# Expert items handled in pairs: one row gather for two experts, the scatter between the activation transposes

**Profiler page.** The page is one execution under the profiler, slowest core; times in us unless marked ns, Lnnn a source line. Parts: engine busy times, 40 slices in busy tenths (PEclk is TensorE's granted clock), DMA queues, the critical chain, the costliest instruction groups (busy, mean ns, idle before and its releaser), DMA issues.

```text
span 1375.1 us, 20536 instructions
## 1 busy us (share of the span) xinstructions
PE 1307.8 (95%) x8342; PEld 707.9 (51%) x8342; DVE 353.8 (26%) x843; ACT 192.1 (14%) x457; POOL 43.3 (3%) x98
## 2 busy tenths in 40 slices
PE   7999889879898999999999999999999999999998
PEld 6898777758786334333443344433334333334333
DVE  3364642341224412112121122211212211212212
ACT  2242234411231000000000000000000000000000
POOL 7100001100000000000000000000000000000000
PEclk9999988999997999999999999999999999999999
DMA  7354211119631889999999999999999999999996
GB/s 236 123 120 129 70 55 32 33 32 372 239 131 39 367 344 422 428 430 428 429 428 428 429 429 428 428 429 428 429 429 427 429 428 428 429 428 428 429 429 269
DMA packets 75833, 442.40 MB, mean 322 GB/s; under 512 B 18720, under 2 KB 49550, under 8 KB 50958
## 3 DMA queue, kind: packets, MB, share of 16 engines
q1 hardware_dynamic: 75630, 441.26, 78.5%
q0 software_dynamic: 160, 0.52, 0.1%
HBM read 440.72 MB, written 1.05 MB: 321 GB/s over the span
## 4 chain that ended last, share of the span: by engine, by line
PE 61%; DMA 32%; DVE 4%; ACT 1%; issue 1%; POOL 0%; SPq 0%; DVEq 0%; ACTq 0%
DMA sb_ring<-in_mlp_w 32%; PE ps L906 20%; PE ps L356 9%; PE ps L958 8%; PE ps L684 6%; PE ps L879 4%; PE ps L888 2%; PE ps L555 2%; PE ps L917 1%; PE ps L717 1%; PE ps L407 1%; PE ps L425 1%; DVE sb_qx L994 1%; ACT sb_ring L1478 1%; PE ps L945 0%
## 5 line engine op out<-in xcount | busy, mean ns | idle before, releaser
L906 PE MATMUL ps<-sb_ring,sb_hnT 128*64 128x512 f32 x2016 | 454.1, 598 | 10.8 <-DMA sb_ring<-in_mlp_w 10.8
L906 PEld LDWEIGHTS ps<-sb_ring,sb_hnT 128*64 128x64 f32 x2016 | 136.2, 137 | 322.8 <-issue 269.2
L958 PE MATMUL ps<-sb_ring,sb_hnT 128*64 128x512 f32 x1024 | 226.8, 595 | 0.0
L958 PEld LDWEIGHTS ps<-sb_ring,sb_hnT 128*64 128x64 f32 x1024 | 70.6, 137 | 133.4 <-issue 133.4
L1443 DVE TENSOR_SCALAR sb_wsl<-ps 128x256 f32<-128x256 f32 x64 | 26.8, 419 | 414.8 <-PE ps L906 414.8
L879 PE MATMUL ps<-sb_wsl,sb_h 128*128 128x64 f32 x1056 | 125.0, 278 | 1.2 <-DVE sb_wsl L1329 1.2
L879 PEld LDWEIGHTS ps<-sb_wsl,sb_h 128*128 128x128 f32 x1056 | 123.8, 196 | 1.3 <-DVE sb_wsl L1329 1.3
L1478 ACT ACTIVATE sb_wsl<-sb_wsl 128x256 f32<-128x256 f32 x64 | 26.6, 416 | 555.5 <-DVE sb_wsl L1443 555.5
L356 PE MATMUL ps<-sb_hnT,sb_wsl 128*128 128x256 f32 x448 | 98.8, 380 | 1.8 <-DVE sb_hnT L1008 0.9
L1478 ACT ACTIVATE sb_hnT<-ps 128x256 f32<-128x256 f32 (+1 forms) x112 | 51.0, 456 | 295.7 <-PE ps L958 212.6
L356 PEld LDWEIGHTS ps<-sb_hnT,sb_wsl 128*128 128x128 f32 x448 | 84.8, 190 | 14.2 <-DVE sb_hnT L1008 1.2
(11 more groups left out here) (344 smaller groups left out, 944.6 us busy)
## 6 DMA issues: line engine op xcount, KB each, us to landing
sb_ring<-in_mlp_w SPq DMA_DIRECT2D x190, 2048.0 KB, 22.5
sb_wsl<-in_w_in SPq DMA_DIRECT2D x10, 1024.0 KB, 5.8
sb_wsl<-in_xk_w SPq DMA_DIRECT2D x4, 1024.0 KB, 5.1
sb_wsl<-in_xv_w SPq DMA_DIRECT2D x4, 1024.0 KB, 5.1
sb_wsl<-in_xq_w SPq DMA_DIRECT2D x4, 1024.0 KB, 10.1
sb_wsl<-in_xo_w SPq DMA_DIRECT2D x4, 1024.0 KB, 5.1
sb_wsl<-in_w_in SPq DMA_DIRECT2D x8, 256.0 KB, 4.3
sb_wsl<-in_w_out SPq DMA_DIRECT2D x8, 256.0 KB, 4.1
```

Of the source, the lines that this page charges most:

```text
L906: mm = pe.matmul(psum[64 * half:64 * half + 64, 4 + n, :], xgT[:, k, :], w[:, at + 512 * half:at + 512 * half + 512], start=False, stop=k ...
L958: mm = pe.matmul(psum[64 * o2:64 * o2 + 64, 7, :], actT[:, 2 * n + m, 64 * q:64 * q + 64], ring[:, at + 512 * o2:at + 512 * o2 + 512], sta ...
```

**Old kernel.**

| what | value |
|---|---|
| time, median of 3 runs | 1375.79 us (1373.70 to 1377.25) |
| the profiled execution: its time, its span | 1376.84 us, 1375.1 us |
| PE busy | 1307.8 us (95%) |
| DVE, ACT busy | 353.8 us (26%), 192.1 us (14%) |
| DMA, mean over the span | 322 GB/s |
| weight pieces | x190, 2048 KB each |
| L879 gather matmuls 128x64 | x1056, 125.0 us busy |
| L888 scatter matmuls 64x512 | x256, 63.6 us busy (8 of them take 1.99 us) |
| granted PE clock, share of full speed | 0.80 at 425 to 430 us (PE busy 1.82 of 5 us), 0.50 at 430 to 445 us, 1.00 from 455 us on |
| L1329, one operation that makes a 128x64 part of `sel` | about 0.27 us (two take 0.53 us) |

**Reference program.**

```python
def moe_ffn(x, router_w, router_b, mlp1_w, mlp1_b, mlp2_w, mlp2_b):
    xt = x.reshape(T, D)
    logits = (xt @ router_w + router_b).astype(jnp.float32)
    top_v, top_i = lax.top_k(logits, TOP_K)
    gate = jax.nn.softmax(top_v, axis=-1)
...
    def expert_block(args):
        tok, wr, e = args
        hb = xpad[tok] @ mlp1_w[e] + mlp1_b[e]
        yb = clamped_swiglu(hb) @ mlp2_w[e] + mlp2_b[e]
        return yb * wr[:, None].astype(yb.dtype)
```

**Patch.** Rows of two items are gathered at once: `sel` and `xgT` are 128 columns wide, the gather writes two PSUM banks, and is done once for two items, after the odd item's activation transposes. The scatter moves from between the `hidden` halves to between the activation transposes, into the place of the gather; the transposes of the gated matrix move between the halves, with two buffers for `selgT`. VectorE makes four parts of `sel` for a pair and fills the slots in two operations. The loops run over pairs, and the last pair is written out behind them, without a gather.

```diff
--- before.py
+++ after.py
@@ -34,7 +34,8 @@
 SLOTS = 64
 EXTRA = (T * TOPK) // (SLOTS + 1)
 ITEMS = NE + EXTRA
-ICOLS = ITEMS + 1
+ICOLS = ITEMS + 3
+PAIR = 2 * SLOTS
 CH = 64
 PIECE = 4096
 PIECES = 24576 // PIECE
@@ -205,11 +206,13 @@
         xpt = view(hn, 512, 2, 2, P)
 
         hf = hnT[:, :, :].rearrange("p a b -> p (a b)")
-        xgT, actv, actT, yb = view(hf, 0, KD, SLOTS), view(hf, 512, 512), view(hf, 1024, 4, P), view(hf, 1536, 512)
+        xgT, actv, actT = view(hf, 0, KD, PAIR), view(hf, 1024, 512), view(hf, 1536, 4, P)
         gl, ll, sg = (view(wsl, 512 * i, 2, 256) for i in range(3))
-        selg, sel, selgT = view(wsl, 1536, TT, P), view(wsl, 1792, TT, SLOTS), view(wsl, 1920, TT, P)
-        bias1, bias2 = view(wsl, 2176, 512), view(wsl, 2688, 512)
-        gate4, gateT = view(wsl, 3200, TT, 4, NE), view(wsl, 3456, TT, P)
+        selg, sel = view(wsl, 1536, TT, P), view(wsl, 1792, TT, PAIR)
+        selgT = [view(wsl, 2048 + 256 * par, TT, P) for par in range(2)]
+        bias1, bias2 = view(wsl, 2560, 512), view(wsl, 3072, 512)
+        gate4, gateT = view(wsl, 3584, TT, 4, NE), view(wsl, 3840, TT, P)
+        yb = view(wsl, 4096, 512)
         kf = kxT[:, :, :].rearrange("p a b -> p (a b)")
         lw, le, key, pick = (view(kf, 64 * i, TT, NE) for i in range(4))
         chosen, place = view(kf, 256, TT, NE), view(kf, 320, TT, NE)
@@ -876,20 +879,20 @@
 
                 for k in range(KD):
                     for tt in range(TT):
-                        mm = pe.matmul(psum[:, 4, k * SLOTS:(k + 1) * SLOTS], h[:, tt, k * P:(k + 1) * P],
+                        mm = pe.matmul(psum[:, 4 + k // 4, k % 4 * PAIR:(k % 4 + 1) * PAIR], h[:, tt, k * P:(k + 1) * P],
                                        sel[:, tt, :], start=tt == 0, stop=tt == 1)
                 mm.then_inc(sem("gathered"), 1)
 
-            def scatter():
+            def scatter(par):
 
                 for tt in range(TT):
                     for o2 in range(2):
                         r = slice(64 * o2, 64 * o2 + 64)
-                        mm = pe.matmul(psum[:, 2 * tt + o2, :], selgT[r, tt, :], yb[r, :],
+                        mm = pe.matmul(psum[:, 2 * tt + o2, :], selgT[par][r, tt, :], yb[r, :],
                                        start=False, stop=False, skip_group_check=True)
                 mm.then_inc(sem("scattered"), 1)
 
-            def hidden(i, n, first, second):
+            def hidden(i, par, n, first, second):
 
                 for k in range(KD):
                     at = 8192 * n + 1024 * k
@@ -903,49 +906,51 @@
                             pe.wait_ge(sem(f"piece_in_{c}"), (i + 1) * 16 if first or n else i * 16)
                         w = ring
                     for half in range(2):
-                        mm = pe.matmul(psum[64 * half:64 * half + 64, 4 + n, :], xgT[:, k, :],
+                        mm = pe.matmul(psum[64 * half:64 * half + 64, 4 + n, :],
+                                       xgT[:, k, SLOTS * par:SLOTS * par + SLOTS],
                                        w[:, at + 512 * half:at + 512 * half + 512], start=False, stop=k == KD - 1)
                     if 1024 * (k + 1) % PIECE == 0:
                         mm.then_inc(sem("piece_used"), 1)
 
-            def item(i, first=False, second=False):
-                pe.wait_ge(sem("slots_in"), i + 1)
+            def item(j, par, first=False, second=False, last=False):
+                i = j * 2 + par
+                pe.wait_ge(sem("slots_in"), j * 2 + 2)
                 pe.wait_ge(sem("hot"), i + 1)
                 pe.wait_ge(sem("swiglu"), i * 2 + 1)
                 for g in range(4):
                     n, half, r = g // 2, g % 2, slice(NE * g, NE * g + NE)
                     pe.matmul(psum[64 * half:64 * half + 64, 4 + n, :], hot[r, :], bias1[r, :], start=True, stop=False)
-                hidden(i, 0, first, second)
+                hidden(i, par, 0, first, second)
+                pe.wait_ge(sem("gated"), i + 1)
+                pe.wait_ge(sem("y_out"), i + 1)
+                for tt in range(TT):
+                    mm = pe.transpose(psum[:, 7, tt * P:(tt + 1) * P], selg[:, tt, :], ident[:, :])
+                mm.then_inc(sem("gated_turned"), 1)
                 if first:
                     pe.wait_ge(sem("gate_spread"), 1)
                     for tt in range(TT):
                         mm = pe.transpose(psum[:, 6, tt * P:(tt + 1) * P],
                                           gate4[:, tt, :, :].rearrange("p a b -> p (a b)"), ident[:, :])
                     mm.then_inc(sem("gate_turned"), 1)
-                else:
-                    pe.wait_ge(sem("y_out"), i + 1)
-                    scatter()
-                hidden(i, 1, first, second)
-                pe.wait_ge(sem("gated"), i + 1)
-                for tt in range(TT):
-                    mm = pe.transpose(psum[:, 7, tt * P:(tt + 1) * P], selg[:, tt, :], ident[:, :])
-                mm.then_inc(sem("gated_turned"), 1)
+                hidden(i, par, 1, first, second)
                 if first:
-
                     pe.wait_ge(sem("gate_taken"), 1)
-                    for g in range(4):
-                        r = slice(NE * g, NE * g + NE)
-                        pe.matmul(psum[:, g, :], gateT[r, g // 2, :], bias2[r, :], start=True, stop=False,
-                                  skip_group_check=True)
-                pe.wait_ge(sem("selected"), i + 2)
                 for n in range(2):
                     pe.wait_ge(sem("swiglu"), i * 2 + 2 + n)
                     pe.wait_ge(sem("act_out"), i * 2 + 1 + n)
                     for m in (2 * n, 2 * n + 1):
                         mm = pe.transpose(psum[:, 6, m * P:(m + 1) * P], actv[:, m * P:(m + 1) * P], ident[:, :])
                     mm.then_inc(sem("act_turned"), 1)
-                    if n == 0:
-                        gather()
+                    if n == 0 and first:
+                        for g in range(4):
+                            r = slice(NE * g, NE * g + NE)
+                            pe.matmul(psum[:, g, :], gateT[r, g // 2, :], bias2[r, :], start=True, stop=False,
+                                      skip_group_check=True)
+                    elif n == 0:
+                        scatter(1 - par)
+                if par and not last:
+                    pe.wait_ge(sem("selected"), j + 2)
+                    gather()
                 pe.wait_ge(sem("selgT"), i + 1)
                 for n in range(2):
                     pe.wait_ge(sem("act_out"), i * 2 + 2 + n)
@@ -965,14 +970,17 @@
             pe.wait_ge(sem("selected"), 1)
             pe.wait_ge(sem("bias_in"), 32)
             gather()
-            item(0, first=True)
-            item(1, second=True)
+            item(0, 0, first=True)
+            item(0, 1, second=True)
             pe.wait_ge(sem("tabled"), 1)
-            n_items = pe.value_load(tabi[0:1, 0:1], min_val=NE, max_val=ITEMS)
-            with pe.Fori(2, n_items) as i:
-                item(i)
-            pe.wait_ge(sem("y_out"), n_items + 1)
-            scatter()
+            last_pair = pe.value_load(tabi[0:1, 0:1], min_val=NE // 2 - 1, max_val=(ITEMS + 1) // 2 - 1)
+            with pe.Fori(1, last_pair) as j:
+                for par in range(2):
+                    item(j, par)
+            for par in range(2):
+                item(last_pair, par, last=True)
+            pe.wait_ge(sem("y_out"), last_pair * 2 + 3)
+            scatter(1)
 
 
         def unit_stat(kind, u):
@@ -1323,11 +1331,13 @@
             residual("xout", "crossed", "norm_ffn_g")
             roots("crossed")
 
-            def choose(i):
+            def choose(j):
 
                 for tt in range(TT):
-                    ins = dve.tensor_scalar(sel[:, tt, :], iotas[:, 0:SLOTS], rank[:, tt, bass.ds(i, 1)],
-                                            st[:, 6 + tt:7 + tt], ALU.is_equal, ALU.mult)
+                    for par in range(2):
+                        ins = dve.tensor_scalar(sel[:, tt, SLOTS * par:SLOTS * par + SLOTS], iotas[:, 0:SLOTS],
+                                                rank[:, tt, bass.ds(j * 2 + par, 1)], st[:, 6 + tt:7 + tt],
+                                                ALU.is_equal, ALU.mult)
                 ins.then_inc(sem("selected"), 1)
 
 
@@ -1399,10 +1409,13 @@
                     link(dve.tensor_tensor(it3, it2, items(gate[:, tt, 0:NE]), ALU.mult))
                     link(dve.reduce_sum(gate[:, tt, NE:ITEMS], it3, AX))
 
-                link(dve.tensor_scalar(tabf[:, 0:1], upto[:, NE - 1:NE], float(NE), None, ALU.add))
+                link(dve.tensor_scalar(it4[:, 0:8], iotas[:, 0:16:2], upto[:, NE - 1:NE], None, ALU.is_lt))
+                link(dve.reduce_sum(tabf[:, 0:1], it4[:, 0:8], AX))
+                link(dve.tensor_scalar(tabf[:, 0:1], tabf[:, 0:1], float(NE // 2 - 1), None, ALU.add))
+                link(dve.tensor_scalar(tabf[:, 63:64], tabf[:, 0:1], 2.0, 2.0, ALU.mult, ALU.add))
```

(47 more changed lines are left out.)

**Forecast.** The weight stream, not TensorE, was taken to bound the expert part, so only the stream's two ends pay: 1375.8 - 1.8 (front) - 1.6 (tail) = 1372.4 us, shaded to 1372.8 for the longer loop body; range 1370.0 to 1376.8.

**After the run.** New time over old: 0.9956, so close to no change.

| | before | after |
|---|---|---|
| time, median | 1374.19 us (1371.86 to 1377.25) | 1368.39 us (1366.83 to 1370.14) |
| ratio, 95% interval | | 0.9956 (0.9941 to 0.9971) |
| span of the profiled execution | 1375.1 us | 1366.1 us |
| PE busy | 1307.8 us (95%) | 1258.0 us (92%) |
| instructions of the gather | 1056, 64 columns | 512, 128 columns |

The changed kernel is faster by 0.44%, 5.8 us. The medians here are of more runs than the 1375.79 us that stands above, so the ratio is the number to go by. About 50 us of PE work are gone, and about a ninth of that shows in the time.

The account below looks back on a forecast made before the run.

Parts of the forecast that it names:

- bound by the stream of weights: Expert part, mid-run: DMA engines full at 428 GB/s, 29.4 us per item; about 56 us of saved PE work becomes waiting.
- the front: Start of the expert part, up to the stream's last gap: item 0's gather saved, net about 1.8 us earlier.
- the tail: Last item: unused gather of 3.68 us goes, scatter of 1.99 us takes its place, saving about 1.6 us.
- making the first gather 128 columns wide: First gather: 128 columns should cost no more than 64, being paced by weight loads; no term in the sum.
- a danger: Mid-run waits, about 3 us per item: PE's clock might fall, say 1385 us; held unlikely, slower in all 0.08.

**Why the prediction was right about the stream and wrong about the size.**

The prediction was 1372.8 us, 3 us faster, most likely within 0.3%, with a lower bound of 1370.0 us. Measured were 1368.39 us against 1374.19 us, ratio 0.9956 (0.9941 to 0.9971), 5.8 us faster.

**That the expert part is bound by the stream of weights, so that the PE work saved in mid-run pays nothing: right.** Both kernels move 428 GB/s from 1000 to 1060 us and take 29.4 us per item, and PE's waits for pieces of weights grew from 10.8 to 48.8 us. The saving was forecast as about 56 us; PE's busy time fell by 50 us. With the gathers in the changed kernel's loop done twice, 50 us of work put back, the time from the first selection matrix to the end was 932.9 us against 933.2 us. The Trainium skill, "DMA: Bandwidth & Descriptors", section "Where 436 GB/s comes from", gives a ceiling of 435 GB/s for the path into SBUF; the 428 GB/s here lie just below it, and the trace agrees. The same section says that the HBM side, at about 358 GB/s, binds transfers from HBM to SBUF; these weights come from HBM at 428 GB/s on one core, so here the measurement decides.

**That the front (the start of the expert part, up to the last gap in the stream of weights) pays by the gather that item 0 no longer has: right.** The forecast was 3.52 us less, 0.5 us more for the wider selection, 0.7 for a second fill of the slots and 0.4 of waiting for item 0's second activation; it called this 1.8 us in all, while the terms give 1.9. Measured, without what the clock did: 2.78 us gained behind the first half of item 0's first-weight matmuls (3.1 forecast), 0.45 lost to the selection and 0.60 to the fills, 1.7 us. The stream's last gap ends that much earlier. These are readings of the two chains of waits; no run took this step by itself.

**That the tail pays 1.6 us by leaving out the unused gather: right.** The forecast was a gather of 3.68 us out and a scatter of 1.99 us in, which is 1.7 us rather than 1.6. It paid 1.5 us (19.1 for 20.6 us from PE's start on the last item's fourth piece to the end), and with a gather put back in the changed kernel's last item that stretch took 22.5 us.

**That making the first gather 128 columns wide changes nothing on the front but the selection and the fill: this is the step that failed.** The prediction said of it only that it should cost no more than at 64 columns, being paced by its weight loads, and left it out of the sum. At full clock that is nearly so (3.57 against 3.52 us). But the first gather runs right after the routing, at the lower clock level of 0.50, 1.2 GHz. The table before shows 0.50 from 430 to 445 us, and the prediction itself named the fall at 430 us, yet its sum had no term for when the clock comes back. With 64 columns the clock came back 11.2 us after the gather's start, in both profiles of the kernel before; with 128 columns 3.9 us after it. So the wide gather took 5.70 us in place of 7.11, the bias matmuls behind it 1.09 in place of 1.98 and the first half of item 0's first-weight matmuls 7.02 in place of 7.72: 3.0 us, all on the chain that starts the stream. The kernel before with its first gather alone made 128 columns wide, and the selection and fill in as many operations as that needs, showed the same 5.72, 1.09 and 7.02 us, and was faster by a ratio of 0.9976 (0.9965 to 0.9987), though it saves no matmul. The wide gather also writes two PSUM banks in place of one, in every run that has it, so the banks are not ruled out as the reason. The prediction did name the clock, but only as a danger, that it might fall in the waits of mid-run; it stayed at 1.00 through waits of 1.3 us. (It called that loss some per cent, and its 1385 us is 0.7%.)

So the main cause of the 5.8 us, and of their being more than the forecast 3, is the clock that comes back earlier under the wide first gather. By the chains of waits of the two profiled executions it gave 3.0 us, the rest of the front 1.7 us and the tail 1.5 us, 6.2 us from the first selection matrix to the end (939.4 to 933.2 us). Half of the gain is the side effect of a wider matmul at one place. Its size is not fixed: in the changed kernel with a gather put back at the end the clock came back 5.9 us after the first gather's start, that gather took 6.67 us, and the same rows gave 2.0 us.

The profiled executions differ by 9.0 us. The other 2.8 us lie ahead of the first selection, where no instruction was changed, and go with the half-clock stretches of the parts before it: the offset comes in between 218 and 265 us, where the granted clock was 0.59 against 0.79 (220 to 228 us) and 0.79 against 1.00 (260 to 268 us). Across the eight profiles taken that start varies from 426.65 to 435.25 us. Some of the measured ratios may carry a part of it. The mean granted clock was 0.982 or 0.983 in all six executions of the changed kernel, but 0.979 or 0.980 in seven of eight of the changed kernel with the loop's gathers done twice, whose first gather is just as wide and whose ratio is 0.9963. So the stretches ahead of the expert part differ between programs that are the same there; why was not found. Dummy matmuls placed in the routing, meant to take the clock out of the comparison, did not hold it up.

The Trainium skill, "TensorE: Matmul & The Clock Gate", section "Part 1: The HAM clock gate", says that a monitor sets the clock to half or full by how busy the array has been of late, and that the point of return varies from run to run. The trace agrees with the two levels, 0.50 and 1.00, and with the variation: with a wide first gather the clock came back between 3.3 and 5.9 us after its start in five kernels. Under a narrow one, 64 columns, it was 10.6 to 11.2 us in three profiles (in one of them, with dummy matmuls, the clock fell only 0.3 us after the gather's start). Busy time in the profile did not decide it: under the narrow gather PE was busy 4.00 of the 4 us from 436 to 440 us, and the clock stayed at 0.50.

**What to carry to other kernels.**

Work taken from an engine in a stage that a full weight stream paces was worth nothing here; look for the stream's last gap at its start and for what stands behind its last piece, and cost only those two. When a stage starts at the lower clock level, ask what the first matmuls there do to it: here the first gather, made twice as wide for about 0.5 us more of selecting and filling (1.04 us for 0.59 and 0.83 for 0.76, in the kernel before with that alone), had the clock back 7 us sooner; that is worth a trial wherever such a group stands first. Compare profiles from a common event on, not by their spans, when the parts ahead of the change vary by more than the effect.

**What was not expected of the hardware.**

- At clock 0.50, the gather of 32 instructions with 64 columns took 7.1 us, with TensorE and its weight loads busy throughout (4.00 of 4 us at 436 to 440 us), and left the clock down; it came back only 3.4 us into the 512-column matmuls that followed. With 128 columns the same 32 weight loads took 5.4 to 6.7 us, because the clock came back inside them.
- Twenty-one dummy matmuls of 128 columns, put around the routing, did not keep the clock at 1.00: with 64 columns it fell 0.3 us into the first gather, while TensorE worked, and that gather took 6.82 us; with 128 columns it fell just before, and the gather took 5.42 us.
- In one stretch that no edit touched, 220 to 228 us, the granted clock was 0.57 to 0.61 in three profiles, 0.79 in two and 1.00 in three. The kernels whose profiles show 1.00 there with dummies were 6 us ahead at 244 us.
